# Packed last tile: the sample sequences' states read and updated through operands laid out with zeros

### What is the reference?

```python
# gated DeltaNet, one chunk of one sequence, all heads
delta = u - jnp.einsum('bhck,bhkv->bhcv', w, s)
o = jnp.exp(cum)[..., None] * jnp.einsum('bhck,bhkv->bhcv', qc, s) + jnp.einsum('bhij,bhjv->bhiv', qk, delta)
s_new = jnp.exp(last)[..., None] * s + jnp.einsum('bhck,bhcv->bhkv', jnp.exp(last - cum)[..., None] * kc, delta)
# Mamba-2 SSD, one chunk
y_inter = jnp.exp(cum)[..., None] * jnp.einsum('bign,bgrpn->bigrp', cc, h)
h_new = jnp.exp(last[:, 0])[..., None, None] * h + jnp.einsum('bjgrp,bjgn->bgrpn', xdt * jnp.exp(last - cum)[..., None], bc)
```

### What was edited?

Four things, all in the packed tile:

- The transposed q and k of a half are doubled by two matmuls with the identity's halves, so that two sequences' states can lie on 128 partitions; VectorE copies them into lanes of 32 columns with zeros where the row is not the sequence's own. For each head, four matmuls for k and four for q then add up in PSUM, and yield the 64 rows directly. The DeltaNet states are stored two sequences to a partition set.
- These products and the right side move ahead of the inversion.
- In the state updates the kdec and delta rows (DeltaNet) or the B columns (Mamba) carry the zeros, made by wide masked copies. The decay of the states is applied in one wide operation for each half, and in four for Mamba.
- C is laid on lanes in the same way, four sequences to a lane. The Mamba state update moves behind the second half of the mixed rows, its matmuls between the blocks of the out projection; the store of the Mamba states and two loads move with it.

```diff
+                def doubled(hf):
+                    for name, a in (("DUPk", 0), ("DUPq", 2)):
+                        b = U.open(pe, name, hf)
+                        for side in range(2):
+                            for j in range(2):
+                                last = mm(bank[b][side * HD:(side + 1) * HD, j * 256:(j + 1) * 256], ident[:, j * HD:(j + 1) * HD],
+                                          kqb[:, 12 * hf + a:12 * hf + 12:3, 0:SAMPLE], start=True, stop=True, skip_group_check=True)
+                        U.filled(last, name, hf)
+
+                def with_states(hf):
+                    pe.wait_ge(S["states_in"], 16)
+                    for name, dup, own, a in (("KS_p", "DUPk", own_k, 0), ("QS_p", "DUPq", own_q, 2)):
+                        U.taken(pe, dup, hf)
+                        b = U.open(pe, name, hf)
+                        for i in range(8):
+                            for lane in range(2):
+                                for half in range(2):
+                                    mm(bank[b][32 * lane:32 * lane + 32, i * HD:(i + 1) * HD], own[:, 2 * (i % 2 * 4 + i // 2) + lane, half, :],
+                                       spk[:, 8 * hf + i, 2 * lane + half, :], start=(half == 0), stop=(half == 1), skip_group_check=True)
+                        for i in range(4):
+                            p = 4 * hf + i
+                            last = mm(bank[b][SAMPLE:PACK, i * P:(i + 1) * P], kqb[:, 3 * p + a, SAMPLE:PACK], B["S"][:, p, :],
+                                      start=True, stop=True, skip_group_check=True)
+                        U.filled(last, name, hf)
...
# TensorE, behind the transposed A and ahead of the inversion
+                    if packed:
+                        with_states(hf)
                     at("inv0", hf)
...
# TensorE, behind the inversion
-                    if packed:
-                        pe.wait_ge(S["states_in"], 16)
-                        for hh in range(8 * hf, 8 * hf + 8):
-                            p, j = hh // 2, hh % 2
-                            for name, a in (("KS", 0), ("QS", 2)):
-                                b = U.open(pe, name, hh)
-                                U.filled(mm(bank[b][0:R, :], kqb[j * HD:(j + 1) * HD, 3 * p + a, 0:R],
-                                            spk[j * HD:(j + 1) * HD, p, :, :], start=True, stop=True), name, hh)
-                        with_state(hf)
                     at("r", hf)
...
# TensorE, Mamba
-                    for hh in range(H):
-                        b = U.open(pe, "YC", hh)
-                        U.filled(mm(bank[b][0:R, :], B["bct"][:, 2 + hh // 8, 0:R], hpk[hh], start=True, stop=True), "YC", hh)
+                    pe.wait_ge(S["own_c"], 2)
                     for g in range(GROUPS):
                         b = U.open(pe, "YC_p", g)
+                        for h0, ap in pieces[g]:
+                            at_h = slice((h0 - 8 * g) * HD, (h0 - 8 * g + ap.shape[1]) * HD)
+                            for lane in range(2):
+                                for i in range(4):
+                                    mm(bank[b][32 * lane:32 * lane + 32, at_h], own_c[:, g, lane, i, :], ap[:, :, 4 * lane + i, :],
+                                       start=(i == 0), stop=(i == 3), skip_group_check=True)
...
-                    for hh in range(H):
-                        pe.wait_ge(S["seg_made"], H + hh + 1)
-                        b = U.open(pe, "HU", hh)
-                        U.filled(mm(bank[b][:, :], bcol(hh // 8)[0:R], by_seg[0:R, hh % 2, :, :], start=True, stop=True), "HU", hh)
...
                 at("mix")
                 for n in range(8):
+                    if packed and n >= 4:
+                        pe.wait_ge(S["own_b"], 1)
+                        for i in range(4 * n - 16, 4 * n - 12):
+                            lane, j, g = i // 8, i // 2 % 4, i % 2
+                            b = U.open(pe, "HU", i)
+                            U.filled(mm(bank[b][:, :], own_b[32 * lane:32 * lane + 32, g, j, :],
+                                        xdtl[32 * lane:32 * lane + 32, g * 512:(g + 1) * 512], start=True, stop=True), "HU", i)
                     if n >= 4:
                         out_block(n)
...
# VectorE
+                def own_rows(hf):
+                    for name, to in (("DUPk", own_k), ("DUPq", own_q)):
+                        b = U.ready(v, name, hf)
+                        U.read(tt(to, bank[b][:, :].rearrange("p (a n) -> p a n", n=32).unsqueeze(2).to_broadcast([P, 16, 2, 32]),
+                                  lane_mask[:, 0:2, :].unsqueeze(1).to_broadcast([P, 16, 2, 32]), ALU.mult), name, hf)
...
-                        for hh in range(8 * hf, 8 * hf + 8):
-                            for name, to, n in (("KS", ks, 0), ("QS", qs, 1)):
-                                b = U.ready(v, name, hh)
-                                U.read(tt(own[:, n], bank[b][0:R, :].rearrange("p (s d) -> p s d", s=DEC_B),
-                                          bc_last(seg[:, 0:DEC_B], HD), ALU.mult), name, hh)
-                                U.taken(v, name, hh)
-                                last = v.tensor_reduce(out=to[:, (hh % 8) * HD:(hh % 8 + 1) * HD],
-                                                       in_=own[:, n].rearrange("p s d -> p d s"), axis=AX, op=ALU.add)
...
                     at("r", hf)
                     if packed:
-                        first_output(hf, qs)
+                        v.wait_ge(S["kdec"], 1)
+                        tt(by_side, kdec[0:SAMPLE, 512 * hf:512 * hf + 512]..., of_side..., ALU.mult).then_inc(S["sides_made"], 1)
+                        U.taken(v, "DEL", hf)
+                        for n in range(2):
+                            tt(by_pair[n], B["delta"][0:SAMPLE, n * 256:(n + 1) * 256]..., of_pair..., ALU.mult).then_inc(S["pairs_made"], 1)
+                        some = spk[:, 8 * hf:8 * hf + 8]
+                        v.wait_ge(S["states_in"], 16)
+                        c.mark(tt(some, some, el[:, 8 * hf:8 * hf + 8].unsqueeze(3).to_broadcast([P, 8, 4, HD]), ALU.mult))
...
+                def sample_states():
+                    for g in range(GROUPS):
+                        hg = HT[:, g * 512:(g + 1) * 512]
                         c(tt(heads(hg), heads(hg), per_head(elast_pack[:, H + 8 * g:H + 8 * g + 8, DEC_B]), ALU.mult))
                         b = U.ready(v, "HUm", g)
                         U.read(tt(hg, hg, bank[b][:, :], ALU.add), "HUm", g)
+                    for h0, n, ap in part:
+                        c.mark(tt(ap, ap, elast_pack[:, H + h0:H + h0 + n, 0:DEC_B].unsqueeze(3).to_broadcast([P, n, DEC_B, HD]), ALU.mult))
+                    c.sync()
+                    for i in range(2 * DEC_B):
+                        s, g = i // 8 * 4 + i // 2 % 4, i % 2
+                        b = U.ready(v, "HU", i)
+                        for h0, ap in pieces[g]:
+                            a0 = (h0 - 8 * g) * HD
+                            last = tt(ap[:, :, s, :], ap[:, :, s, :], heads(bank[b][:, a0:a0 + ap.shape[1] * HD]), ALU.add)
+                        U.read(last, "HU", i)
...
                 v.scalar_tensor_tensor(out=y, in0=y, scalar=B["ssy"][0:R, 1:2], in1=B["ssm_g"][0:R, :], op0=ALU.mult,
                                        op1=ALU.mult).then_inc(S["mix_ready"], 1)
+                if packed:
+                    sample_states()
                 peer.vector_mid(v)
                 at("mix")
```

More of the change, by code:

```diff
@@ L848, in pe_order @@
             U.add(3 * s + 1, "RAWb", hf, s)
-        if not packed:
-            U.add(2, "KS_p", hf)
-            U.add(5, "QS_p", hf)
+        if packed:
+            U.add(2, "DUPk", hf)
+            U.add(5, "DUPq", hf)
+        U.add(2, "KS_p", hf)
+        U.add(5, "QS_p", hf)
         for s in range(2):
@@ L881, in pe_order @@
     if packed:
[L882 to L889, removed]
+        for name in ("YC_p", "HUm"):
+            for g in range(GROUPS):
+                U.add(g, name, g)
+        for n in range(2 * DEC_B):
+            U.add(n % 2, "HU", n)
     else:
@@ L1029, in mix_tile @@
             homes = [ap[:, 0:n * DEC_B * HD].rearrange("p (h s d) -> p h s d", s=DEC_B, d=HD) for ap, n in homes]
-            hpk = [ap[:, i] for ap in homes for i in range(ap.shape[1])]
             part = [(sum(a.shape[1] for a in homes[:i]), ap.shape[1], ap) for i, ap in enumerate(homes)]
-            own, by_seg = (ap[0:PACK].rearrange("p (n s d) -> p n s d", s=DEC_B, d=HD) for ap in (B["h"], B["z"][:, D:2 * D]))
-            ks, qs = (B["T1"][0:PACK, i].rearrange("p h n -> p (h n)") for i in range(2))
-            yc = B["sq"][0:PACK, :]
+            pieces = [[(max(h0, 8 * g), ap[:, max(0, 8 * g - h0):min(n, 8 * g + 8 - h0)]) for h0, n, ap in part
+                       if h0 < 8 * g + 8 and h0 + n > 8 * g] for g in range(GROUPS)]
+            room = [B["h"], B["z"][:, D:2 * D]]
```

(131 more changed lines are left out.)

69 lines of the change are left out of this document (28 added, 41 removed).

### Where does the old version spend its time?

How to read it: one execution, slowest core, us unless ns; L and a number is a source line. 1 busy time by engine, 2 the same in 40 slices (tenths; PEclk the granted TensorE clock), 3 DMA queues, 4 the chain that set the end, 5 groups by cost and what they waited for, 6 DMA issues and landing times. The chain is left out here.

```text
span 5085.0 us, 52741 instructions
## 1 busy us (share of the span) xinstructions
PE 3402.6 (67%) x17388; PEld 1931.7 (38%) x17388; DVE 3346.0 (66%) x7242; ACT 722.4 (14%) x2591; POOL 2707.1 (53%) x2288
## 2 busy tenths in 40 slices
PE   7978366599885666566499988476567546656206
PEld 5675352254551541442244464263244122211001
DVE  5335896598546896677587643697588757785480
ACT  2131210111310210210122121211111020000000
POOL 1000476466434675675365524576576666526675
PEclk9988678699897778778699989777877766578659
DMA  5453588799767899999799857889999986759768
GB/s 184 142 190 116 188 266 326 291 392 353 294 248 302 306 338 370 332 360 362 287 336 341 312 188 296 324 277 355 364 338 376 358 310 229 289 214 390 271 235 330
DMA packets 467261, 1497.45 MB, mean 294 GB/s; under 512 B 60096, under 2 KB 122240, under 8 KB 454416
## 3 DMA queue, kind: packets, MB, share of 16 engines
q0 software_dynamic: 324864, 1141.04, 60.7%
q1 hardware_dynamic: 120912, 330.45, 17.5%
q10 hardware_dynamic: 21216, 22.60, 1.4%
HBM read 1480.29 MB, written 55.52 MB: 302 GB/s over the span
## 5 line engine op out<-in xcount | busy, mean ns | idle before, releaser
L2094 POOL DMA_INDIRECT e_ring<-peer_u,e_idx x1152 | 1465.8, 1272 | 745.8 <-DVE e_dots L2130 333.8
L2094 POOL DMA_INDIRECT e_ring<-peer_v,e_idxT x1104 | 1194.5, 1082 | 865.8 <-PE e_ff L2246 452.7
L2130 DVE CUSTOM_DVE_ANT_0 e_ring<-e_ring,e_x 128x1024 f32<-128x1024 f32 (+1 forms) x1152 | 1382.3, 1230 | 337.2 <-DMA e_ring<-peer_u,e_idx 328.2
L2246 PE MATMUL e_ff<-e_ring,e_strips 128*32 128x512 f32 x4416 | 727.8, 758 | 547.5 <-DMA e_ring<-peer_v,e_idxT 492.3
L352 PE MATMUL p_ps<-p_hT,p_w 128*128 128x256 f32 (+2 forms) x1728 | 567.8, 483 | 0.0
L2246 PEld LDWEIGHTS e_ff<-e_ring,e_strips 128*32 128x32 f32 x4416 | 163.7, 126 | 1007.7 <-issue 1006.3
L352 PEld LDWEIGHTS p_ps<-p_hT,p_w 128*128 128x128 f32 x1728 | 327.7, 195 | 209.1 <-issue 130.2
L1129 POOL CAST hidden<-delta 128x128 bf16<-128x128 f32 (+1 forms) x9 | 2.8, 309 | 624.4 <-DMA delta<-hidden 604.4
L376 PE MATMUL p_ps<-p_w,p_hT 128*128 128x512 f32 (+1 forms) x576 | 249.8, 596 | 0.0
L1883 DVE MAX8 top<-kb_kdec 128x8 f32<-128x128 f32 (+1 forms) x144 | 40.2, 279 | 301.0 <-ACT kb_kdec L1606 301.0
L1259 PE MATMUL bank<-X,atp 128*128 128x128 f32 (+1 forms) x1120 | 171.1, 306 | 95.7 <-DVE XT L1687 82.3
(11 more groups left out here) (349 smaller groups left out, 4768.9 us busy)
## 6 DMA issues: line engine op xcount, KB each, us to landing
p_w<-w_in SPq DMA_DIRECT2D x156, 512.0 KB, 7.0
wbuf<-wc SPq DMA_DIRECT2D x56, 1024.0 KB, 8.0
wbuf<-w_out SPq DMA_DIRECT2D x40, 1024.0 KB, 10.3
e_ring<-peer_u,e_idx POOLq DMA_INDIRECT x1152, 6.5
e_ring<-peer_v,e_idxT POOLq DMA_INDIRECT x1104, 6.6
atp<-w_out SPq DMA_DIRECT2D x16, 1024.0 KB, 9.6
kb_kdec<-w_out SPq DMA_DIRECT2D x16, 1024.0 KB, 11.7
atp<-wc SPq DMA_DIRECT2D x16, 1024.0 KB, 8.1
```

Source lines behind the costliest of these rows:

```text
L2094: g.indirect_dma_start(out=self.ring[:, i % RING, :], out_offset=None, in_=table[:, :], in_offset=at, bounds_check=NEXP - 1, oob_is_err=Fa ...
L2130: v.tensor_tensor_reduce(out=self.ring[0:U, i, :], in0=self.ring[0:U, i, :], in1=self.x[0:U, :], scale=1.0, scalar=0.0, op0=ALU.mult, op1= ...
L2246: last = nc.tensor.matmul(self.ff[i][32 * j:32 * j + 32, :], self.strips[:, self.strip_of[t] % NSTRIP, j, 31 - s:63 - s], self.ring[:, sel ...
```

### How long did it take before?

| what | us |
|---|---|
| median of 3 runs | 5108.69 |
| lowest, highest | 5092.82, 5108.99 |
| the profiled execution's own time | 5086.77 |
| its span in the profile | 5085.0 |
| PE busy | 3402.6 (67%) |
| VectorE (DVE) busy | 3346.0 (66%) |
| GpSimd (POOL) busy | 2707.1 (53%) |
| ScalarE (ACT) busy | 722.4 (14%) |
| moved from and to HBM | 302 GB/s over the span |

### What was predicted before the run?

The expert-gather stream, stalled by long VectorE blocks, was taken to end the packed tile's stage. About 23 us gained in each DeltaNet half and 40 in Mamba, less some 8: near 78 us, so 5030 us, range 5000 to 5070.

### Faster or slower?

Faster: a run takes 1.6% less time than it did.

The kernel after takes 5026.07 us (median of 4 runs, 5019.88 to 5027.73) against 5108.84 us before (4 runs, 5092.82 to 5114.65): ratio 0.9843, 95% interval 0.9822 to 0.9865, or 82.8 us less by the medians. The profiled execution after took 5019.88 us; the one before, 5086.77 us, was quicker than any of its 4 runs, so the two profiles differ by less than the medians.

What follows compares the result with a forecast made beforehand.

Steps and rivals of the forecast that it cites:

- The mechanism: Last tile's mixing: the expert-gather stream ends the stage, standing still when VectorE or TensorE reaches no expert step too long.
- the DeltaNet halves: Packed tile's state reads and updates: shorter VectorE blocks take away about 23 us of gather stall in each half.
- the Mamba part: Packed tile's Mamba reads and update: about 40 us of gather stall gone.
- the 8 us to be taken off: Whole stage: some 8 us of the gain comes back because the transfers are then the limit.
- The small matmuls: TensorE, 64 in each half: at most 19 us a half at 299 ns each, probably half, partly under gathers.
- the moved update: Mamba update beside the out projection: about 33 passes of 0.68 us, still holding up expert rows some 22 us.
- the long wait of 67.8 us: Longest of three gather waits laid to long VectorE blocks between expert steps, 108 us together.
- all waits beside the three longest: Gather waits in the stage outside those of 20.4, 20.0 and 67.8 us: about 30 us more.
- The rival: Small matmuls and Mamba products at full latency, delayed out projection and weight loads: near 5130 us; slower given 0.04.

Runs made afterwards that it cites:

- The DeltaNet part of the change alone: Kernel before with only the DeltaNet edits, keeping the Mamba code and loads of before: 5047.54 us beside 5102.51, ratio 0.9887.
- the Mamba part, 25.5 us alone: Kernel before with only C and B on lanes and the Mamba update moved, DeltaNet code of before: 5077.03 us beside 5102.51, ratio 0.9955.

### Why was the prediction right, and which terms missed?

**The main cause of the measured outcome.** The kernel is 82.8 us faster because the gathers of expert rows, which GpSimd issues into a ring of 12 slots beside the mixer, stand still less in the packed tile's stage. Their waits over 1 us fell from 179.5 to 111.0 us, 68.4 of the 75.5 us by which the stage got shorter, and in the two DeltaNet halves (eight heads each) from 62.0 to 9.0. The DeltaNet part of the change alone gave 55.0 us. That long blocks on VectorE cause such waits was shown by adding 54 us of idle VectorE passes to the kernel after: in two blocks of 27 us, where the old masked reads (products with a mask and reductions over the sequences) stood, it took 5063.1 us, and spread over the checkpoints between the gathered rows 5034.6 us, with the same busy time of VectorE. It is mostly the length of the block between two expert steps that costs, not the work as such. For the Mamba part, 25.5 us alone, the cause is read from the traces and not isolated by a run.

**The direction and the sum.** Forecast were 5030 us and a gain near 78 us; measured were 5026.1 and 82.8. The mechanism, a stage that ends with the stream of gathers, held: in all eight profiled executions the stage's length less the gathers' waits and their own time is 116 to 120 us. Of the terms, three were mis-sized, and that the sum came so near is in part luck: the DeltaNet halves gave 9 us more than their 46, the Mamba part 14.5 less than its 40, and the 8 us to be taken off did not show.

**The DeltaNet halves were forecast at 23 us each, 46 together.** With that part alone the kernel took 5047.5 us against 5102.5, 55.0 us less. Blocks of idle passes with the reads' old durations gave back about 32 us of stage time, so VectorE's part of the masked reads explains more than half of it. How the rest divides was not tried: the state update is shorter, the reads stand in a new place ahead of the inversion, and TensorE's 32 products of 512 columns are gone, 52 us of its busy time, whose weight loads waited 37.7 us for VectorE's masked reads. The old waits of 20 us ended with TensorE; the 11 us that the idle passes brought back ended with VectorE.

**The small matmuls were forecast at up to 19 us for each half, probably half of that, from the 299 ns of one record.** They took about 4 us: the 58 first records of 64 columns started and ended within 1.84 us. The mean duration in a group is the time of one record from start to end; consecutive records overlap, and their pace, here 32 ns, is what a sum needs.

**The Mamba part was forecast at 40 us; alone it gave 25.5.** The step that missed is the moved update, said to hold up expert rows for some 22 us, so that most of the long wait of 67.8 us would go. That wait is still 60.9 us. The update's own passes took 24 us, near the forecast, but it held VectorE for 42.7 us: for 18.5 of them VectorE waited for products that TensorE issues behind blocks of the out projection, a wait that the sum put at nothing. And the next slot of the ring belonged to an expert output whose norm comes on VectorE behind the update. Putting the sixteen products first removed some of these waits (18.5 to 10.9 us) and gained nothing, 5020.0 us against 5019.4: in that trace the gathered rows landed 14.6 us after their issue in place of 5.6, beside state stores and weight loads that ran at the same time. The update was moved off the path to the out projection, but not out of the way of the gathers. What the Mamba part did gain came in the main behind the long wait, where the gathers' other waits fell from 42 to 19 us with that part alone (ahead of it they grew by 12). Part of that is the load of z, an input of the tile, that VectorE had waited 7.2 us for and that the change issues earlier. The forecast had put all waits beside the three longest at about 30 us; over the whole stage they were 71.

The additions of that update are cut in 40 pieces, and a piece is dear: 284 ns for 128 columns, 554 for 384, against 687 for 512 in one. The Trainium skill's "VectorE: DVE Perf Modes", section on the TRN2 errata, states a fixed part for each instruction: a float32 tensor-tensor of N elements takes (N+151)/0.96 ns. By that formula 128 elements are estimated at 291 ns and 512 at 691; the trace agrees within 3%.

**The 8 us that were to come back because the transfers are then the limit** are not seen apart: the two parts alone add up to 80.5 us, and the whole gave 82.8 beside other runs of before, or 80.1 at the same ratio. The transfers' share of the stage rose from 0.78 to 0.89. That they are near the limit shows where the sixteen products came first: there the DMA engines' share was full behind the update, and 11 us that the gathers had won were lost again.

**The rival** (the products at full latency and the delayed out projection eat the gain, near 5130 us) did not come about: the tile's own norm behind the projection starts 78 us earlier than before. The waiting that it names was there, 18.5 us in the update, but it cost far less than was saved.

### What carries over to other kernels?

Where a prefetch ring runs beside other work, look at the issuer's waits and what ended them: a block on a consumer that is longer than the ring lets the issuer stand still (here 27 us against 12 gathers at 1.3 us each: waits of 11.1 and 8.7 us), and the same work spread between the consumer's steps costs much less (8 us of stage time against 32 for two such blocks). Sums over a mask were cheaper here as zeros in the matmul's stationary operand than as products and reductions on VectorE: the DeltaNet reads took 54 us of VectorE and 52 of TensorE before, and 5 us of masked copies and 15 of TensorE (7 to double q and k, 8 with the states) after. When work moves off one path, ask which queue it now stands ahead of: here the moved update stood ahead of the norm whose store freed the ring's next slot.

### What did the runs show of the hardware?

The 64-column matmuls with the states, with 32 output partitions each, ran at about 32 ns a record, TensorE's clock at 1.00 of full (the higher level, 2.4 GHz). The timeline of TensorE after:

```profile
4106.52 1.84 PE L1212 MATMUL bank<-wbuf,h 128*32 128x64 f32 x58
...
4394.96 7.09 PE L1410 MATMUL bank<-wbuf,XT 128*80 128x512 f32 x16
```

The out projection's records of 512 columns, at the same clock, took 7.09 us for 16, 443 ns each, or 55 ns for 64 columns. So narrow products for the two lanes went 1.7 times as fast for a column as wide ones. The Trainium skill's "TensorEngine Tiling (Array Packing)", section Key Properties, says that different tiles can execute loads and matmuls in parallel; the two lanes lie in different 32-partition ranges of the output, which would fit, but no run here separates it.

A gather of expert rows landed 5.6 us (median of 13) after its issue where the DMA engines' share was 0.89 to 0.92, and 14.6 us where it was 1.01 to 1.02 (full).

The stage ahead of the changed one ended between 4066.6 and 4095.7 us of the span in the profiled executions. Positions in two traces are therefore best counted from the start of the stage.
